# The last expert turn of a mixture-of-experts block written out of its loop, with the last norm inside the branch

### What does this kernel compute?

```python
def expert_ffn(xb, w_gu, b_gu, w_d, b_d):
    gu = xb @ w_gu + b_gu
    gate = jnp.minimum(gu[..., :EXPERT_FF], SWIGLU_LIMIT)
    up = jnp.clip(gu[..., EXPERT_FF:], -SWIGLU_LIMIT, SWIGLU_LIMIT)
    glu = gate * jax.nn.sigmoid(SWIGLU_ALPHA * gate)
    return ((up + 1.0) * glu) @ w_d + b_d
...
    x = x + moe_ffn(rms_norm(x, g_ffn_norm[l]), ...)   # weighted sum over the 4 experts of a token
return rms_norm(x, g_final)
```

### What does the change do?

The loop runs seven turns and the eighth is written out behind it, on TensorE, VectorE and ScalarE. In it:

- The last gate and up chunk and the last down chunk come as two loads of 1 MB each, with a semaphore for each.
- In the last expert ScalarE copies the gate sum when it is full, VectorE copies the up sum, and the activation is formed in two halves, so that the first half of the down matmuls waits for the first half alone. The gather of tokens for a next pair, which does not exist, is gone.
- The two column halves of the last down result go to two banks, and ScalarE and VectorE each copy one.
- The last norm is inside the branch and follows each of the four banks as its scatter closes.
- The final gain is no longer loaded as 128 copies (512 KB) in the ring. It is loaded once, as 8 rows of 128, and spread over the partitions by eight matmuls between the two halves of the down product; ScalarE copies the result to where the norm reads it.

The core of the diff:

```diff
     gfin = ring[:, 0, TT * D:TT * D + D]
+    gfin_rows = small[0:KT, 2560:2688]
...
             for n in range(AHEAD, AHEAD + BODY):
                 sp.wait_ge(chunk_done, it * BODY + (last_in_slot(n) + 1))
                 load_expert(n, it)
-        for n in range(AHEAD + turns * BODY, NE * PER_E):
+        for n in range(AHEAD + turns * BODY, NE * PER_E - 3):
             sp.wait_ge(chunk_done, last_in_slot(n) + 1)
             load_expert(n)
-            if n == NE * PER_E - 3:
-                last_here = max(q for q in range(NE * PER_E) if SLOT_AT[q % BODY] == 0)
-                sp.wait_ge(chunk_done, last_here + 1)
-                sp.dma_start(gfin, g_final.rearrange("(a d) -> a d", a=1).to_broadcast([P, D])).then_inc(gfin_here, 16)
+        for n in range(NE * PER_E - 3, NE * PER_E):
+            sp.wait_ge(chunk_done, last_in_slot(n) + 1)
+            if n == NE * PER_E - 2:
+                load_expert(n)
+            else:
+                src, here = ((w_gu_v[:, NE - 1, 3, :], last_gu_here) if n == NE * PER_E - 3 else
+                             (w_dn_v[:, NE - 1, 1, :], last_down_here))
+                for k in range(2):
+                    half = slice(SLOT // 2 * k, SLOT // 2 * (k + 1))
+                    sp.dma_start(expert_slot(n % BODY)[:, half], src[:, half]).then_inc(here[k], 16)
...
         pool.dma_start(ysb[0:NE, :], b_down[0]).then_inc(down_bias_here, 16)
+        pool.wait_ge(most_ready, 1)
+        bank_full(pool, "pos")
+        pool.dma_start(gfin_rows, g_final.rearrange("(k p) -> k p", p=P)).then_inc(gfin_here, 16)
...
-            with act.Fori(0, NE // UNROLL) as it:
+            def turn(it, final):
                 for i, (u, r) in enumerate(body):
                     n = it * m + i
+                    ending = final and i == m - 1
                     if i % 2:
                         act.wait_ge(tr_done, it * (m // 2) + (i // 2 + 1))
                         nc.scalar.activation(pw, turn_bank[:, 0:SEQ], ACT.Copy).then_inc(p_ready, 1)
+                    if ending:
+                        last_expert(it, i, n)
+                        continue
...
+            def last_expert(it, i, n):
+                act.wait_ge(last_gate_full, 1)
+                nc.scalar.activation(raw[:, 0, :], gate_bank, ACT.Copy).then_inc(raw_ready, 1)
+                for h in range(2):
+                    act.wait_ge(last_g, h + 1)
+                    nc.scalar.activation(sg[:, h::2, :], gt[:, h::2, :], ACT.Sigmoid, scale=ALPHA)\
+                      .then_inc(last_sig, 1)
+                nc.scalar.activation(tiny[:, 56:57], tiny[:, 4:5], ACT.Sqrt).then_inc(act_step, 1)
+                act.wait_ge(gfin_turned, 1)
+                for c, b in ((0, turn_bank), (1, gate_bank)):
+                    nc.scalar.activation(gfin[:, 512 * c:512 * c + 512], b, ACT.Copy).then_inc(gfin_ready, 1)
+                act.wait_ge(chunk_done, it * (UNROLL * PER_E) + UNROLL * PER_E)
+                nc.scalar.activation(ysb[halves[i % 2][1], 0:512], out_bank[halves[0][1], :], ACT.Copy)\
+                  .then_inc(y_ready, 1)
+                for t in range(TT):
+                    for c in range(2):
+                        act.wait_ge(closed, 2 * t + c + 1)
+                        nc.scalar.activation(small[:, 512 * c:512 * c + 512], acc(t, c), ACT.Square, scale=D ** -0.5,
+                                             accum_out=tiny[:, 57 + 2 * t + c:58 + 2 * t + c]).then_inc(squared, 1)
+                    act.wait_ge(squared, 2 * t + 2)
+                    act.wait_ge(eps_added, t + 1)
+                    nc.scalar.activation(tiny[:, 4 + t:5 + t], tiny[:, 58 + 2 * t:59 + 2 * t], ACT.Sqrt,
+                                         bias=tiny[:, 2 + t:3 + t]).then_inc(root_ready, 1)
+                act.wait_ge(x_gained, 3)
+                act.wait_ge(rstd_ready, 4)
+                nc.scalar.activation(staged[:, 1, 0:512], staged[:, 1, 0:512], ACT.Copy, scale=tiny[:, 7:8])\
+                  .then_inc(out_ready[1], 1)
+
+            with act.Fori(0, NE // UNROLL - 1) as it:
+                turn(it, False)
+            turn(NE // UNROLL - 1, True)
...
-
-
-        nc.scalar.activation(tiny[:, 56:57], tiny[:, 4:5], ACT.Sqrt).then_inc(act_step, 1)
-        for t in range(TT):
-            act.wait_ge(residual_done, t + 1)
-            for c in range(2):
-                if c:
-                    act.wait_ge(x_gained, 2 * t + 1)
-                nc.scalar.activation(small[:, 512 * c:512 * c + 512], acc(t, c), ACT.Square, scale=D ** -0.5,
-                                     accum_out=tiny[:, 57 + 2 * t + c:58 + 2 * t + c]).then_inc(sq_x, 1)
-            root_of_mean(t, 4 + t)
-        for t in range(TT):
-            act.wait_ge(rstd_ready, t + 3)
-            nc.scalar.activation(staged[:, t, 512:1024], staged[:, t, 512:1024], ACT.Copy, scale=tiny[:, 6 + t:7 + t])\
-              .then_inc(out_ready[t], 1)
...
-                            [:, :, None].to_broadcast([P, KT, FEW])
+                        if not ending:
+                            slot_weights(*slots(it, i + 1, rounds), it * m + (i + 2 + 2 * redone))
+                    if ending:
+                        last_expert(it, u, n_step)
+                        continue
...
+
+            def last_expert(it, u, n_step):
+
+                seen = [0]
+
+                def after(ins):
+                    seen[0] += 1
+                    ins.then_inc(last_step, 1)
+                    dve.wait_ge(last_step, seen[0])
+
+                dve.wait_ge(chunk_done, it * (UNROLL * PER_E) + (UNROLL * PER_E - 2))
+                nc.vector.tensor_copy(raw[:, 1, :], up_bank).then_inc(last_up_copied, 1)
+                for h in range(2):
+                    mine = slice(h, KT, 2)
+                    dve.wait_ge(turned, n_step * 2 + 1)
+                    after(nc.vector.tensor_tensor(gt[:, mine, :], turned_view[0][:, mine, :],
+                                                  bias(it, u, 0)[:, mine, :], ALU.add))
+                    nc.vector.tensor_scalar(gt[:, mine, :], gt[:, mine, :], LIMIT, None, ALU.min).then_inc(last_g, 1)
+                    dve.wait_ge(turned, n_step * 2 + 2)
+                    after(nc.vector.tensor_tensor(ut[:, mine, :], turned_view[1][:, mine, :],
+                                                  bias(it, u, KT)[:, mine, :], ALU.add))
+                    after(nc.vector.tensor_scalar(ut[:, mine, :], ut[:, mine, :], LIMIT, -LIMIT, ALU.min, ALU.max))
+                    dve.wait_ge(last_sig, h + 1)
+                    after(nc.vector.tensor_tensor(gl[:, mine, :], gt[:, mine, :], sg[:, mine, :], ALU.mult))
+                    nc.vector.scalar_tensor_tensor(out=av[:, mine, :], in0=ut[:, mine, :], scalar=1.0,
+                                                   in1=gl[:, mine, :], op0=ALU.add, op1=ALU.mult).then_inc(last_av, 1)
+
+                dve.wait_ge(chunk_done, it * (UNROLL * PER_E) + UNROLL * PER_E)
+                nc.vector.tensor_copy(ysb[halves[1][1], 512:1024], up_bank[halves[1][1], :]).then_inc(last_y, 1)
+
+                def gained(t, c):
+                    dve.wait_ge(squared, 2 * t + c + 1)
+                    nc.vector.tensor_tensor(staged[:, t, 512 * c:512 * c + 512], acc(t, c),
+                                            gfin[:, 512 * c:512 * c + 512], ALU.mult).then_inc(x_gained, 1)
+
+                def with_eps(t):
+                    dve.wait_ge(squared, 2 * t + 1)
+                    nc.vector.tensor_scalar(tiny[:, 2 + t:3 + t], tiny[:, 57 + 2 * t:58 + 2 * t], EPS, None, ALU.add)\
+                      .then_inc(eps_added, 1)
+
+                def root_taken(t):
+                    dve.wait_ge(root_ready, t + 1)
+                    nc.vector.reciprocal(tiny[:, 6 + t:7 + t], tiny[:, 4 + t:5 + t]).then_inc(rstd_ready, 1)
+                    dve.wait_ge(rstd_ready, t + 3)
+
+                dve.wait_ge(gfin_ready, 2)
+                with_eps(0)
+                gained(0, 0)
+                gained(0, 1)
+                root_taken(0)
+                dve.wait_ge(x_gained, 2)
+                nc.vector.tensor_scalar(staged[:, 0, :], staged[:, 0, :], tiny[:, 6:7], None, ALU.mult)\
+                  .then_inc(out_ready[0], 2)
+                with_eps(1)
+                gained(1, 0)
+                root_taken(1)
+                dve.wait_ge(squared, 4)
+                nc.vector.scalar_tensor_tensor(out=staged[:, 1, 512:1024], in0=acc(1, 1), scalar=tiny[:, 7:8],
+                                               in1=gfin[:, 512:1024], op0=ALU.mult, op1=ALU.mult)\
+                  .then_inc(out_ready[1], 1)
+
+            with dve.Fori(0, NE // UNROLL - 1) as it:
+                turn(it, False)
             assert k[0] == 2 * m
...
-        def gained(t):
-
-            for c in (1, 0):
-                if c == 0:
-                    dve.wait_ge(sq_x, 5 + 2 * t)
-                nc.vector.tensor_tensor(staged[:, t, 512 * c:512 * c + 512], acc(t, c), gfin[:, 512 * c:512 * c + 512],
```

(152 more changed lines are left out.)

### Where does the old version spend its time?

How to read it: one execution, slowest core, us unless ns; L and a number is a source line. 1 busy time by engine, 2 the same in 40 slices (tenths; PEclk the granted TensorE clock), 3 DMA queues, 4 the chain that set the end, 5 groups by cost and what they waited for, 6 DMA issues and landing times.

```text
span 1135.1 us, 13657 instructions
## 1 busy us (share of the span) xinstructions
PE 1047.4 (92%) x5361; PEld 510.5 (45%) x5361; DVE 285.1 (25%) x565; ACT 255.7 (23%) x483; POOL 26.5 (2%) x82
## 2 busy tenths in 40 slices
PE   7999999999999999999999999998989899898985
PEld 5967889734343434343343434342424243332332
DVE  6466877311111111112111111111111110101112
ACT  4644564411111111111211111111111111121113
POOL 3040000000000000000000000000000000000000
PEclk9989999899999999999999999999999999999998
DMA  9922358999999999999999999999999999999993
GB/s 334 329 76 96 128 179 295 400 417 428 428 428 428 427 430 428 427 431 427 428 430 427 430 427 428 431 427 429 429 427 429 429 427 431 427 429 428 427 429 131
DMA packets 39986, 432.34 MB, mean 381 GB/s; under 512 B 3971, under 2 KB 5046, under 8 KB 15350
## 3 DMA queue, kind: packets, MB, share of 16 engines
q1 hardware_dynamic: 39664, 431.41, 90.9%
q0 software_dynamic: 224, 0.55, 0.2%
q10 hardware_dynamic: 70, 0.02, 0.0%
HBM read 430.91 MB, written 1.05 MB: 381 GB/s over the span
## 4 chain that ended last, share of the span: by engine, by line
PE 67%; DMA 18%; DVE 6%; SPq 4%; ACT 2%; issue 2%; another core or an unknown queue 1%; DVEq 0%; ACTq 0%
PE psum L1261 64%; DMA ring<-in_w_gu 17%; SPq L463 4%; PE psum L1614 2%; DMA ring<-in_w_in 1%; DVE w_lo L860 1%; DVE small L1209 1%; DVE small L1199 1%; DVE small L1204 1%; DVE small L1210 1%; ACT small L771 1%; DVE small L1206 1%; PE psum L1604 0%; PE psum L1413 0%
## 5 line engine op out<-in xcount | busy, mean ns | idle before, releaser
L1261 PE MATMUL psum<-ring,x 128*64 128x512 f32 x1792 | 401.2, 595 | 25.6 <-DMA ring<-in_w_gu 24.4
L1261 PEld LDWEIGHTS psum<-ring,x 128*64 128x64 f32 x1792 | 124.9, 137 | 282.9 <-issue 234.1
L1261 PE MATMUL psum<-arena,small 128*64 128x512 f32 x768 | 171.0, 594 | 27.5 <-DVE small L1210 27.5
L1199 DVE TENSOR_TENSOR small<-psum,small 128x512 f32<-128x512 f32 x32 | 22.1, 691 | 560.9 <-PE psum L1614 560.9
L771 ACT ACTIVATE small<-psum 128x512 f32<-128x512 f32 x64 | 34.7, 594 | 385.2 <-PE psum L1261 385.2
L1261 PEld LDWEIGHTS psum<-arena,small 128*64 128x64 f32 x768 | 53.8, 137 | 141.3 <-issue 100.5
L782 ACT ACTIVATE x<-psum 64x512 f32<-64x512 f32 x64 | 37.9, 592 | 270.3 <-PE psum L1261 269.5
L1261 PE MATMUL psum<-small,hn 128*128 128x128 f32 x544 | 68.4, 285 | 0.9 <-DVE small L1136 0.9
L1261 PEld LDWEIGHTS psum<-small,hn 128*128 128x128 f32 x544 | 67.0, 200 | 1.0 <-issue 1.0
L1261 PE MATMUL psum<-x,small 128*128 128x512 f32 x136 | 65.6, 606 | 1.3 <-ACT x L782 1.3
L1261 PE MATMUL psum<-ring,small 128*64 128x512 f32 x256 | 58.5, 598 | 0.0
(11 more groups left out here) (237 smaller groups left out, 820.5 us busy)
## 6 DMA issues: line engine op xcount, KB each, us to landing
ring<-in_w_gu SPq DMA_DIRECT2D x112, 2048.0 KB, 42.9
arena<-in_w_down SPq DMA_DIRECT2D x48, 2048.0 KB, 39.5
arena<-in_w_gu SPq DMA_DIRECT2D x16, 2048.0 KB, 41.4
ring<-in_w_down SPq DMA_DIRECT2D x16, 2048.0 KB, 36.9
ring<-in_w_in SPq DMA_DIRECT2D x7, 2048.0 KB, 16.3
ring<-in_w_o SPq DMA_DIRECT2D x2, 2048.0 KB, 7.9
ring<-in_w_fox_out SPq DMA_DIRECT2D x1, 2048.0 KB, 8.0
ring<-in_w_mla_out SPq DMA_DIRECT2D x1, 2048.0 KB, 9.1
```

What stands on the lines that cost most here:

```text
L1199: nc.vector.tensor_tensor(gt, turned_view[0], bias(0), ALU.add).then_inc(gate_read, 1)
L1261: return nc.tensor.matmul(o, lhsT, rhs, start=start, stop=stop, skip_group_check=True)
```

### How long did it take before?

| what | value |
|---|---|
| time, median of 3 runs | 1135.99 us (1135.43 to 1139.77) |
| the profiled execution's own time | 1136.81 us |
| its span, first to last instruction | 1135.1 us |
| busy: TensorE matmul, VectorE, ScalarE | 1047.4, 285.1, 255.7 us |
| weights and other reads | 430.91 MB, 381 GB/s over the span |
| mean granted TensorE clock | 0.991 of full speed |

### What did the forecast say?

Weights were taken to bound the kernel up to about 1112 us, DMA full at 428 GB/s; savings of 2.2, 0.6 and 3.5 us sum to 6.3 off 1135.99, giving 1129.7 us, between 1127 and 1134.5.

### Faster or slower?

Change in run time: -0.37%.

With twelve runs of each, the changed kernel takes 1134.07 us (1130.58 to 1135.64) and the kernel before 1138.15 us (1135.43 to 1139.77; its first three runs are the two fastest and the slowest of the twelve, and the forecast started from their median, 1135.99 us, which lies 2.2 us lower). The ratio is 0.9963, 95% interval 0.9954 to 0.9972, so the change took 4.2 us off (3.2 to 5.2). The profiled execution took 1133.74 us, its span is 1132.0 us.

A forecast was written before the change was run, and what follows sets the result against it.

The forecast's parts named there:

- the last norm: After the last scatter's start: moved inside the branch, the issue gap falls away and squares follow each bank, saving 3.5 us.
- the net of 2.2 us: Last expert, to and through the down product: start 3.7 us earlier, less about 1.5 us for the gain's matmuls.
- The down product was to start 3.7 us earlier: Last expert: activation's first part ready near 1109.2 us, so the down product starts 3.7 us earlier, 1.2 us chunk wait included.
- The down product's own length: Last expert's down product: the forecast gave no term for any change in its length.
- The eight matmuls that spread the gain: Between the halves of the last down product: they give back about 1.5 us of the earlier start.
- The copy of the result by two engines: After the last down product: copying out on two engines instead of twice 0.6 us on one saves 0.6 us.
- The way to the slower side: Written-out turn: six instruction stalls of 2.81 us on TensorE, 5.8 us remaining, 1141.8 us; chance 0.07 slower by over 0.5%.

### Why the kernel became faster by less than forecast

The forecast was 6.3 us off; 4.2 us (3.2 to 5.2) came off. Its time, 1129.7 us, lies 4.4 us under the measured one, and 2.2 us of that are no step of the change: it started from 1135.99 us, the median of three runs, and twelve runs of the kernel before gave 1138.15 us.

The main cause of what was measured is the last norm: with the norm alone moved into the branch, the kernel before fell by 3.9 us (ratio 0.9966), nearly as much as with the whole change. The stretch from the last scatter to the last scale shrank from 10.04 to 5.87 us. The 2.81 us in which VectorE, leaving the branch, waited for nothing that the profile shows are gone from the chain, and each bank's squares start as its scatter closes; which of the two gave how much was not measured apart. The forecast had put 3.5 us on this step, and the trace shows 4.17; it was right in its mechanism and a little low.

The step that failed is the net of 2.2 us on the way to and through the last down product. Three terms made it up:

- The down product was to start 3.7 us earlier, with the fourth chunk in two loads, the dead gather gone and the activation in halves. It did: 3.65 us, counted from the start of the last expert's third gate and up chunk. For the moment at which the activation's first half would be ready the forecast gave no working.
- The down product's own length was taken to stay. It did not: in the profile of the changed kernel its first half took 5.32 us instead of 3.65, with the granted clock at 0.50 until about 1114 us. The gather that was dead for the result had kept TensorE at work until 1112.94 us; without it TensorE stands idle for 1.81 us, having done only 1.5 us of transposes since the gate and up product ended at 1107.2 us. With half as many matmul instructions as the gather had (16, of 2.05 us) put into that gap the clock stayed at 1.00, the half took 3.65 us again, and the kernel took 1131.36 us (ratio 0.9939, 6.9 us off). The Trainium skill's page "TensorE: Matmul & The Clock Gate", in its Part 1, says that a gate sets the clock at one of two levels by how busy the engine has been of late; the trace agrees, with 1.00 and 0.50 and nothing steady between.
- The eight matmuls that spread the gain were put at 1.5 us, from no row, and took 2.0 us, all on the path. They are 16 instructions in the trace, and the dead gather's 32 had taken 3.93 us, so at that pace they come to 2.0 us.

So 3.65 us less 1.76 and 1.97 left about nothing where the clock fell. It does not fall always: of five profiles of kernels with the reworked last expert and nothing in the gap four show the fall of the clock, of three kernels with matmuls there none does. With the reworked last expert alone, and the norm behind the branch as before, one execution fell and one did not, with the same wait of 1.81 us; from the start of the last expert's third chunk to the last scatter they took 22.3 and 20.6 us, and the kernel before 22.6. So the idle gap is the likeliest cause of the fall, and what decides between executions stays open. The same page of the Trainium skill says, in the same part, that the gate's watch runs freely, not from the kernel's start, and that the number of slow matmuls at a kernel's start differs between runs for that; these two executions fit it, though they do not prove the mechanism.

By the times the last expert alone took 1134.82 us (ratio 0.9977), 2.6 us off with 1.0 to 4.2 as the interval, in two groups of runs whose medians lie 4.4 us apart. The slower group has the lower mean granted clock, 0.987 to 0.989 against 0.991 to 0.993; neither profile is of the faster group, and the groups stay unexplained. The gains of the norm alone and of the last expert alone, 3.9 and 2.6 us, add up to more than the 4.2 us of both; their intervals are wide enough to allow it.

The copy of the result by two engines was to save 0.6 us and saved 0.37: VectorE's copy takes 0.70 us and the scatter waits for it.

The way to the slower side, stalls for the instructions of the written-out turn, did not occur. From 985 to 1095 us, which takes in that turn up to its last expert, TensorE was busy 97.77 us, and 97.86 us before, and none of its waits is for issue.

What stays open: from the start of the expert loop to the last expert's third chunk the five profiles of kernels that load the gain as eight rows take 875.8 to 876.7 us; the kernel before, the kernel with the norm alone moved and the changed kernel with the gain loaded as 128 copies take 875.3 to 875.4 us. In two of the five the loop's first matmul also waited 1.54 and 1.83 us, for the load of the down biases on GpSimd's queue, where in the other six profiles it waited 0.85 to 0.90 us, for VectorE. Some 0.4 to 1.5 us of the gain may be lost in the loop, and up to 1 us ahead of it; what in the load would do it was not tried. Nor was the last expert with both repairs, matmuls in the gap and a gain off the path.

### What carries over to other kernels?

Before dead work on TensorE is removed, see what runs in its place: a wait that the dead work covered becomes idle time, and the next matmuls may run at half the clock. Here that took back 1.76 us of the 3.65 that the earlier start had won. When a tail is reworked in several steps, price each by the stretch it ends in: here the cheap move, an epilogue taken inside its branch, gave 3.9 us, and the elaborate one, a rewritten last expert, gave 0.3 us in one profile and 2.0 us in another (2.6 us by the times, 1.0 to 4.2). Compare tails from a common mark, such as a chunk's landing, where the head moves between executions by as much as the change is worth.

### What did the runs show of the hardware?

Behind one and the same wait of 1.81 us on TensorE, in one and the same program, the granted clock was 0.50 in one execution and 1.00 in another; over all kernels with that last expert it fell behind this wait in three profiles of four, and behind a wait of 2.51 us in one. Waits of 1.55 to 1.77 us in the loop, behind a scatter, led to no fall (1.00 from 300 to 1100 us, before and after).

Leaving the branch held VectorE for 2.81 us in the kernel before, and for 2.84 and 2.93 us in two profiles of the changed kernel with the norm put back behind the branch, with nothing to wait for that the profile shows; where the norm runs on inside the branch, the chain from the last scatter has no such gap. The start of the expert loop lay between 223.4 and 225.7 us in eight profiles, with the granted clock at 0.50 to 0.53 from 215 to 220 us in the kernel before and after, and in the kernel with the norm alone moved from 210 to 220 us, where the first gather took 6.76 us instead of the 5.46 of the kernel before. From the loop's start to the last expert's third chunk all eight take 875.3 to 876.7 us, so a late start stays late. Times of one kernel lie up to 6.7 us apart, which is more than this spread of 2.3 us accounts for.
